# Halo rows of a gated convolution: C and H of a pair share one PSUM bank

**Profiler page.** The page is one execution under the profiler, slowest core; times in us unless marked ns, Lnnn a source line. Parts: engine busy times, 40 slices in busy tenths (PEclk is TensorE's granted clock), DMA queues, the critical chain, the costliest instruction groups (busy, mean ns, idle before and its releaser), DMA issues.

```text
span 670.1 us, 7335 instructions; the slowest of 8 cores (666.4 to 670.1 us)
## 1 busy us (share of the span) xinstructions
PE 532.7 (80%) x2614; PEld 246.5 (37%) x2614; DVE 158.4 (24%) x269; ACT 123.5 (18%) x196; POOL 21.9 (3%) x31
## 2 busy tenths in 40 slices
PE   5999999999999998549999976666666666666565
PEld 4888873323367767213333321211211111212111
DVE  3644459666421010212111111001100100000000
ACT  5444412433122212112211110100100100000000
POOL 0100002301100000000000000000000000000000
PEclk9999999999999999659999999999999999999999
DMA  8999969999999999999999999999999999999996
GB/s 252 329 317 329 335 206 296 327 334 332 335 333 334 336 335 336 340 315 336 334 336 336 335 340 328 338 336 342 340 330 324 331 332 315 318 339 316 320 335 227
DMA packets 30964, 216.30 MB, mean 323 GB/s; under 512 B 3472, under 2 KB 3600, under 8 KB 5136
## 3 DMA queue, kind: packets, MB, share of 16 engines
q1 hardware_dynamic: 30704, 215.23, 97.2%
q10 hardware_dynamic: 224, 0.59, 0.4%
HBM read 215.29 MB, written 0.52 MB: 322 GB/s over the span
## 4 chain that ended last, share of the span: by engine, by line
PE 47%; DMA 42%; SPq 7%; DVE 1%; issue 1%; ACT 1%; DVEq 0%; ACTq 0%
DMA w_raw<-in_w_down 21%; PE bank L1234 18%; PE bank L1106 13%; DMA w_raw<-in_w_gate 13%; SPq L506 7%; DMA w_raw<-in_w_up 6%; PE bank L1311 2%; PE bank L1260 2%; PE bank L1326 2%; PE bank L1312 2%; PE bank L1313 2%; DMA resid<-in_x_own 2%; DMA w_raw<-in_k_first 1%; PE bank L1148 1%; PE bank L1170 1%
## 5 line engine op out<-in xcount | busy, mean ns | idle before, releaser
L1234 PE MATMUL bank<-w_raw,fn 128*64 128x512 f32 x704 | 162.3, 597 | 53.3 <-DMA w_raw<-in_w_up 29.3
L1234 PE MATMUL bank<-w_raw,hid 128*64 128x512 f32 x344 | 83.3, 601 | 48.0 <-DMA w_raw<-in_w_down 48.0
L1234 PEld LDWEIGHTS bank<-w_raw,fn 128*64 128x64 f32 x704 | 50.6, 136 | 156.2 <-issue 155.9
L625 ACT ACTIVATE bottom<-bank 64x512 f32<-64x512 f32 x37 | 22.0, 595 | 299.9 <-PE bank L1234 287.4
L1234 PEld LDWEIGHTS bank<-w_raw,hid 128*64 128x64 f32 x344 | 24.6, 136 | 106.0 <-issue 106.0
L1234 PE MATMUL bank<-w_raw,own 128*64 128x512 f32 x256 | 61.2, 604 | 0.0
L1106 PE MATMUL bank<-wh,xh 128*128 128x512 f32 x128 | 50.4, 405 | 7.7 <-ACT wh L599 7.7
L1106 PE MATMUL bank<-w_lo,xh 128*128 128x512 f32 x128 | 49.8, 399 | 0.0
L1106 PE MATMUL bank<-wh,w_lo 128*128 128x512 f32 x128 | 48.7, 389 | 0.0
L1234 PE MATMUL bank<-w_raw,mix 128*64 128x512 f32 x128 | 34.5, 688 | 1.1 <-DVE mix L1057 1.1
L1032 DVE TENSOR_TENSOR resid<-bank,resid 64x512 f32<-64x512 f32 x7 | 4.8, 683 | 123.6 <-PE bank L1234 105.7
(11 more groups left out here) (145 smaller groups left out, 392.9 us busy)
## 6 DMA issues: line engine op xcount, KB each, us to landing
w_raw<-in_w_gate SPq DMA_DIRECT2D x44, 1024.0 KB, 24.3
w_raw<-in_w_up SPq DMA_DIRECT2D x44, 1024.0 KB, 29.0
w_raw<-in_w_down SPq DMA_DIRECT2D x43, 1024.0 KB, 12.2
w_raw<-in_w_in SPq DMA_DIRECT2D x32, 1024.0 KB, 23.0
w_raw<-in_w_out SPq DMA_DIRECT2D x16, 1024.0 KB, 22.5
w_raw<-in_w_v SPq DMA_DIRECT2D x8, 1024.0 KB, 21.4
w_raw<-in_w_k SPq DMA_DIRECT2D x7, 1024.0 KB, 26.1
w_raw<-in_x_rows SPq DMA_DIRECT2D x4, 1024.0 KB, 18.2
```

The costliest lines, as they stand in the source:

```text
L625: act.activation(bottom[:, n % 2, :], bank[OWN:P, BANK[b], :], ACT.Copy).then_inc(s_bottom, 1)
L1234: ins = pe.matmul(bank[rows, BANK[b], :], operand[:, skip + k, 0:OWN], w[:, kk * NB:(kk + 1) * NB], start=first and k < 2, stop=last and k ...
```

**Timings so far.**

| what | value |
|---|---|
| time, median of 2 runs | 670.81 us (670.34 to 671.29) |
| profiled execution, its own time | 671.71 us |
| its span, slowest core | 670.1 us |
| spans of the eight cores | 666.4 to 670.1 us |
| TensorE busy | 532.7 us (80%) |
| VectorE / ScalarE busy | 158.4 us / 123.5 us |
| moved by DMA | 216.30 MB, mean 323 GB/s |
| chain that ended last | TensorE 47%, DMA 42% |

**Reference program.**

```python
xn = rms_norm(h_res, attn_norm_w[l])
proj = jnp.einsum('bsd,de->bse', xn, w_in[l])
...
gate_b = proj[..., o3:o4]
gate_c = proj[..., o4:o5]
hc = proj[..., o5:]
...
attn = attn.reshape(b, s, ATTN_WIDTH)
conv = gate_b * causal_depthwise_conv(gate_c * hc, conv_w[l])
mixed = jnp.concatenate([attn.astype(conv.dtype), conv], axis=-1)
h_res = h_res + jnp.einsum('bse,ed->bsd', mixed, w_out[l])
fn = rms_norm(h_res, ffn_norm_w[l])
g = jnp.einsum('bsd,df->bsf', fn, w_gate[l])
u = jnp.einsum('bsd,df->bsf', fn, w_up[l])
h_res = h_res + jnp.einsum('bsf,fd->bsd', jax.nn.silu(g) * u, w_down[l])
```

**Modification.** C and H of a pair now share a bank: pair 0 bank 2, pair 1 bank 3. In `own` the halo tokens move from columns 64 and 65 to 66 and 67; 64 and 65 are zero. C multiplies with columns 64 to 95, so its halo lands in rows 2 and 3 of each strip; H multiplies with columns 66 to 95, 30 rows of a strip, and adds its halo into rows 0 and 1. One copy per pair takes both out, `fold` has four columns, and four products per turn replace eight. VectorE makes the halo columns of `own` with a multiply of their own, and GpSimd zeroes two pieces.

```diff
-EDGE_BANK = {"C": 2, "H": 3}
+EDGE_BANK = (2, 3)
...
+    FROM_C, FROM_H = OWN, OWN + HALO
...
-    fold = col("fold", [P, HALO])
+    fold = col("fold", [P, 2 * HALO])
...
-            pool.memset(own[:, :, OWN + HALO:OWN + EDGE], 0.0).then_inc(s_edge0, 1)
+            pool.memset(own[:, :, OWN:OWN + HALO], 0.0).then_inc(s_edge0, 1)
+            pool.memset(own[:, :, OWN + 2 * HALO:OWN + EDGE], 0.0).then_inc(s_edge0, 1)
...
-                n = NTH[b] - NTH["C0"]
-                if n >= 2:
-                    act.wait_ge(s_gturn, 1)
-                act.activation(edge["CH".index(b[0])][:, :], bank[:, EDGE_BANK[b[0]], :], ACT.Copy).then_inc(s_edge, 1)
+                n = int(b[1])
+                act.activation(edge[n][:, :], bank[:, EDGE_BANK[n], :], ACT.Copy).then_inc(s_edge, 1)
...
             copy_bottom("C0")
-            edge_out("C0")
...
             copy_bottom("C1")
-            edge_out("C1")
...
-            dve.tensor_reduce(fold[:, :], strips[:, 0:HALO, :], AX.X, ALU.add).then_inc(s_fold, 1)
+            dve.tensor_reduce(fold[:, :], strips[:, 0:2 * HALO, :], AX.X, ALU.add).then_inc(s_fold, 1)
...
-                n = OWN + HALO
-                dve.tensor_scalar(own[:, k, 0:n], turned_x(k)[:, 0:n], norm_col(k), None, ALU.mult).then_inc(s_own, 1)
+                dve.tensor_scalar(own[:, k, 0:OWN], turned_x(k)[:, 0:OWN], norm_col(k), None, ALU.mult).then_inc(s_own, 1)
+                dve.tensor_scalar(own[:, k, FROM_H:FROM_H + HALO], turned_x(k)[:, OWN:OWN + HALO], norm_col(k), None,
+                                  ALU.mult).then_inc(s_own, 1)
...
-                pe.wait_ge(s_edge, 2 * b + 2)
+                pe.wait_ge(s_edge, b + 1)
...
-                for w in range(2):
-                    for k in range(HALF):
-                        first = HALF * OWN + (w * HALF + k) * HALO
-                        ins = pe.matmul(bank[:, TURN_BANK, first:first + HALO], edge[w][:, k * P:(k + 1) * P], fold[:, :],
-                                        start=True, stop=True)
+                for k in range(HALF):
+                    first = HALF * OWN + 2 * k * HALO
+                    ins = pe.matmul(bank[:, TURN_BANK, first:first + 2 * HALO], edge[b][:, k * P:(k + 1) * P], fold[:, :],
+                                    start=True, stop=True)
...
-                    ins = pe.matmul(bank[kk * EDGE:(kk + 1) * EDGE, EDGE_BANK[b[0]], :], own[:, k, OWN:OWN + EDGE],
-                                    w[:, kk * NB:(kk + 1) * NB], start=k < UK, stop=k >= KT - UK)
+                    first = FROM_C if b[0] == "C" else FROM_H
+                    rows = kk * EDGE, kk * EDGE + OWN + EDGE - first
+                    ins = pe.matmul(bank[rows[0]:rows[1], EDGE_BANK[int(b[1])], :], own[:, k, first:OWN + EDGE],
+                                    w[:, kk * NB:(kk + 1) * NB], start=b[0] == "C" and k < UK,
+                                    stop=b[0] == "H" and k >= KT - UK)
...
-                    elif b in ("C1", "H1"):
-                        pe.wait_ge(s_edge, 1 if b == "C1" else 2)
```

More of the change, by code:

```diff
@@ L800, in stream @@
                 dve.wait_ge(s_sq, k + 1)
-                dve.wait_ge(s_own, k + 1)
+                dve.wait_ge(s_own, 2 * k + 2)
                 dve.scalar_tensor_tensor(out=turned_x(k, w_lo), in0=turned_x(k), scalar=norm_col(k),
@@ L895, in gated_out @@
                 src = bank[:, TURN_BANK, 0:HALF * OWN].rearrange("p (k s) -> p k s", s=OWN)
-                rows = bank[:, TURN_BANK, HALF * OWN:HALF * OWN + 2 * HALF * HALO].rearrange("p (w k s) -> p w k s", w=2, s=HALO)
+                rows = bank[:, TURN_BANK, HALF * OWN:HALF * OWN + 2 * HALF * HALO].rearrange("p (k w s) -> p w k s", w=2, s=HALO)
                 dve.tensor_copy(gated_t[:, tiles, HALO:HALO + OWN], src).then_inc(s_gt, 1)
@@ L1273, in _ @@
                         pe.wait_ge(s_kfree, 1)
-                        pe.wait_ge(s_own, KT)
+                        pe.wait_ge(s_own, 2 * KT)
                     elif b == "Q1":
@@ L1278, in _ @@
                         pe.wait_ge(s_kfree, 4)
-                        pe.wait_ge(s_edge0, 1)
-                    elif b in ("C1", "H1"):
-                        pe.wait_ge(s_edge, 1 if b == "C1" else 2)
+                        pe.wait_ge(s_edge0, 2)
                 ins = unit(name, own, KT)
@@ L1306, in x_tile @@
                 else:
-                    pe.wait_ge(s_edge, 4)
+                    pe.wait_ge(s_edge, 2)
                 d, d_hi = slice(kk * P, (kk + 1) * P), slice(k % 2 * P, (k % 2 + 1) * P)
```

**Effect.** The edit hardly moved the run time (-0.38%).

Over 39 runs of the changed kernel and 38 of the kernel before, the ratio of undisturbed runs is 0.9962, with a 95% interval of 0.9950 to 0.9974. On the 670.81 us of before that is 668.3 us, 2.5 us less.

A forecast was written before the change was run, and what follows sets the result against it. The prediction took the weight stream to set the end, with TensorE never idle at 145 to 205 us. Of 1.9 us saved on TensorE it let 0.4 us through: 670.81 - 0.4 = 670.4 us, range 668.0 to 672.4.

The forecast's parts named there:

- 1.9 us of TensorE in all: Two turns of the gate: halving the small products with `fold` saves 0.94 us of TensorE per turn.
- Buffers freed 1.9 us earlier find a queue that is already full: Weight stream behind the change: it sets the end, so only a small part, 0.4 us, reaches the final time.
- Copies and VectorE: Two of four ScalarE edge copies dropped, none shown waited for; 16 small VectorE multiplies added, at most 4 us, within idle time.
- the bound of 4 us for 16 of them: Added two-column VectorE multiplies: at most 16 x 0.25 us, against 41 us of VectorE idle in 15 to 110 us.
- sums of 30 rows would run one by one: H sums: strips of 30 rows might not overlap, time up to 682.2 us; given little, slower by over 2% 0.04.
- The price of 11.4 us: H sums without overlap: eight units at 8 x (4 x 0.605 - 1.00) us, delaying the buffers TensorE frees.

**Why the prediction held its range and missed its mechanism.**

The forecast was 670.4 us, 0.4 us faster, within 668.0 to 672.4; measured were 668.3 us by the ratio, 2.5 us faster with an interval of 1.7 to 3.4. Side and range hold, the size was short by a factor of six. That the range held is in part luck: the prediction put the time at 668.9 us if all of its 1.9 us came through, so the measured 668.3 us lies beyond everything that it had a term for, and 0.3 us inside the lower end.

The main cause is the number of small products in the two turns of the gate. Halving them made TensorE arrive 3.5 us earlier at the end of the attention (149.5 instead of 153.0 us from the first edge sum on), and the weight stream, which ran short at 285 to 315 us, ran short by 0.70 MB less: the next weight load waits for TensorE to free a place, and it started 3.8 us earlier. The kernel before with only half of the small products, and nothing else of the change, had a mean span of 660.2 us against 662.9 us, the whole gain. The changed kernel with its small products issued twice took 0.9989 of the time of the kernel before (0.9976 to 1.0003), little or no gain.

- **"1.9 us of TensorE in all": half of it.** The turns did shrink as worked out, 1.88 to 0.98 us each, 1.7 us on the stretch. Missed was the clock: behind a turn of eight small products seven of eight cores fell to half clock, which cost 153.0 - 151.2 = 1.8 us. The page of the profile shows the slowest core, and that one was the only core without the fall; the same window on core 0 would have shown a granted clock of 0.58 at 179.5 to 183 us. The page "TensorE: Matmul & The Clock Gate" of the Trainium skill, in its part on the clock gate, ties the lower clock to idle time. Here TensorE's rows had it busy for 3.26 of the 3.50 us in which the burst ran, and the changed kernel, with the same 3.26 us, kept its clock; so the measurement decides. Eight thin products (2 or 4 columns) per turn lost the clock, and four thin ones with three wide ones, of the same length together, kept it at 1.00. (That TensorE is never idle at 145 to 205 us was nearly so: 0.14 us at 177 us.)

- **"Buffers freed 1.9 us earlier find a queue that is already full": wrong, and the step that failed.** It rested on two windows of one core, 265 to 290 and 330 to 670 us; the dip lies mostly between them, and on that core it was slight (320 GB/s at 305 to 315 us, where the mean of the eight is 295). In windows of 10 us and over all cores the stream dips to 304, 319 and 295 GB/s between 285 and 315 us, because TensorE, waiting for values and then 10 us for the load of the core's own input rows, frees no buffers: on core 2 the weight queue waited 14.5 us for TensorE and issued nothing until 297.5 us, and after the change until 294.8 us. With that load left out the rates from 295 us on are 335 and 343 GB/s, in the kernel before too, and TensorE's 3.5 us change the stream by 0.05 MB instead of 0.70. So an engine that idles later can still be on the path: what it does ahead of a shortage decides how long the shortage lasts. The end moved by 2.5 of the 3.5 us; why 1.0 us stayed behind wasn't measured by itself. The rates account for 2.1 us.

- **Copies and VectorE: right that they count for little.** Two copies of 598 ns less and 16 multiplies more are both in the changed kernel with its products doubled, and it took the time of the kernel before within its interval, which leaves them 1.6 us at most. The two-column multiply costs 224 ns, nearly as much as the 251 ns of 64 columns; the bound of 4 us for 16 of them held (3.6 us), and TensorE stayed 95.00 of 95 us busy over them.

- **The fear that sums of 30 rows would run one by one, up to 682.2 us: didn't come.** One entry lasts 604 ns and the four strips of a unit 0.99 us, as with 32 rows. (The price of 11.4 us had also counted only one of the two entries that each product has.) The page "TensorE: Matmul & The Clock Gate" of the Trainium skill, in its architectural detail on the array, has a product's position in the array go by strips of 32; the trace agrees, 30 rows overlap like 32.

**What to carry to other kernels.**

Count bursts of thin matmuls (2 to 4 columns here) twice: for their own time, 1.88 us / 8 = 0.24 us each, and for the clock behind them, 1.8 us on a core that lost it; look at the granted clock in short windows on several cores, not only on the slowest. Before calling a stretch "bound by the stream", look for dips of its rate in short windows that leave nothing out, and on several cores, above all behind the places where the consumer waits. Work saved ahead of such a dip can reach the end, here 2.5 of 3.5 us, although the DMA share reads 0.98 over the 340 us behind it.

**What the runs showed of the hardware that was not expected.**

- The granted clock fell with TensorE idle for no more than 0.24 us in the 3.5 us from 176.0 to 179.5 us, in which the burst ran. In the kernel before, with eight small products per turn, 7 of 8 cores lost it near 180 us; with four none of 16 did (the changed kernel and the kernel before with half of them). Over the profiles of all eight kernels, and the cores that were at full clock up to the first turn, 24 of 28 lost it behind a turn of eight small products and none of 28 with four (six of these with three wide ones beside them). It isn't the same for every core: with the changed kernel's products doubled, one core of eight kept its clock through both turns, and one lost it behind each, near 154 and near 181 us.
- A VectorE multiply of 128x2 values took 224 ns beside 251 ns for 128x64: almost all of it is fixed.
